# Attention heads mixed with tokens on the partitions, normed along the row and transposed back

## Chip, core and metric

The program runs on one core of one Trainium2 chip. Times are device microseconds of one execution. Of its engines four matter here: TensorE (PE; weight loads are shown apart as PEld), VectorE (DVE), ScalarE (ACT) and the queue of SyncE (SP) that issues the DMAs. Each works through its own list of instructions in the order written, and they meet through semaphores only.

## What is computed

One inference step of a trunk of two layers, for 512 prompt tokens and 32 decode tokens (544 columns in all), width 1024, in float32. A layer adds three residual branches: a mixer (four differential attention heads, four mLSTM heads, a short convolution, joined by `w_out`), a cross attention, and a SwiGLU. The change is in the attention heads of the mixer. Cut to what matters:

```
s = einsum('bqhcd,bkhcd->bchqk', q, k) * D_A**-0.5           # two score maps, c = 0, 1
p = softmax(where(visible, s + bias, -inf))
a = p[:, 0] - lam * p[:, 1]
o_a = einsum('bhqk,bkhv->bqhv', a, v)                         # 128 values per head and token
o_a = rmsnorm(o_a, g_att.reshape(H_A, DV_A)) * (1.0 - lam_init)   # over the 128 values of a head
x = x + concat([o_a, h_m, o_c]) @ w_out
```

## The kernel before

**Layout.** Activations lie feature-major: 128 features on the partitions, 544 tokens along the row. A projection is a product with a weight tile that DVE and ACT split into a high and a low part (`w_hi` on ACT at L1027, `w_lo` on DVE at L1227), three products for each 128 rows of the sum (L773, L775, L776). These projections are nearly all of PE's work.

**Order.** `build_layer` writes, for each layer, one list of steps that all engines walk; each engine does its own part of a step. In the attention stage a list of phases is woven with halves of projection tiles ("fillers", `ATT_FILL`, `TAIL_FILL`): a phase is a few attention steps, then a filler. There are 20 attention jobs, (head, i): i = 0 to 3 are blocks of 128 prompt tokens, i = 4 the 32 decode tokens. In phase n PE does `a_score` of job n (L931, L933, L934), `a_mix` of job n-3 (L954) and `a_prob` of job n-2 (L942, transposes of the probabilities), then its filler. DVE does `a_soft` of job n-1 (L1554 to L1557) and `a_score` of job n (L1544 frees the score banks, L1548 gives ACT its shift). ACT evacuates `a_mix` (L1149) and `a_prob` (L1141), splits a weight, and does `a_exp` of job n (L1133).

**A head's end.** When a head's last mix, that of its decode tokens, is done, a chain of steps norms it. In the same phase ACT squares the whole head (`f_square`, L1158), PE sums the squares of each token over the partitions with a product by ones (`f_sum`, L554, L555: five stationary operands, one column each), and DVE turns the sums into inverse roots by three Newton steps (L1326, L1327, L560 to L564). Two phases later PE spreads the roots over the partitions (`f_scale`, L814, L821: five products of a broadcast root with the identity, into work banks 3 and 2) and DVE multiplies head, gain and bank in place (L1567). ACT and DVE later split the head for `w_out` (`f_split`, L1167, L1570). The last head has no two phases: its `f_sum`, the first part of `out` tile 0, its `f_scale` and the next part follow one another after the last filler. The two mLSTM head tiles (4 and 5) go through the same steps in phases 0 to 5 and stay as they are.

**Banks.** Work bank 3 takes every `a_mix` and the 512 prompt columns of every `f_scale`. PE may write it again only when its reader has freed it: ACT after an `a_mix`, DVE after an `f_scale`. In a phase with an `f_scale`, `a_mix` comes just before it, so PE waits there for ACT's evacuation; the `a_mix` of the next phase waits for DVE's L1567. `a_score` writes banks 0 and 1, which DVE frees in L1544 of the job before.

**Products in float32** (scores, mixes, sums) show two PE instructions each in the trace; a transpose shows one.

Of the kernel before, what the change touches and what calls it, by code (L numbers as in the profile page):

```python
# [10 lines left out]
ALU = mybir.AluOpType  # L11
# [3 lines left out]
P = 128  # L15
# [18 lines left out]
EPS = 1e-6  # L34
# [63 lines left out]
def build_layer(l, units, tiles, early):  # L98
# [81 lines left out]
    for n in range(len(jobs) + 3):  # L180
        ph, behind = [], []
        if 1 <= n <= len(jobs):
            ph.append(("a_soft", jobs[n - 1]))
        if n < len(jobs):
            ph.append(("a_score", jobs[n]))
        if n >= 3:
            ph.append(("a_mix", jobs[n - 3]))
            if jobs[n - 3][1] == NQ:
                ph.append(("f_square", jobs[n - 3][0]))
                finish[n] = [("f_sum", jobs[n - 3][0])]  # L190
                scale[n + 2] = jobs[n - 3][0]
        if 2 <= n < len(jobs) + 2:
            ph.append(("a_prob", jobs[n - 2]))
        if n < len(jobs):
            ph.append(("a_exp", jobs[n]))
        if n in scale and scale[n] < H_A - 1 or n in (3, 5):
            ph.append(("f_scale", scale[n]))
        behind += finish.get(n, []) if n < len(jobs) + 2 else []
        if n < len(jobs) and jobs[n][1] == 0 and jobs[n][0]:
            behind.append(("a_turn", jobs[n][0]))  # L200
        phases.append((ph, behind))
# [62 lines left out]
def wide_norm(l, j):  # L264

    return j in (1, 2) or (l, j) == (1, 0)


def banks_of(l, kind, j):
    if kind in ("norm_sum", "norm") and wide_norm(l, j):  # L270
        return (3, 2) if kind == "norm_sum" else ()
    banks = {"norm_sum": (2,), "norm": (2, 3),
             "rows_last": (1,), "rows_carry": (2,), "rows_turn": (0,),
             "ml_score": (0, 1, 2, 3), "ml_turn": (0, 1, 2, 3), "ml_state": (0, 2), "ml_out": (1, 3),
             "a_turn": (2, 3), "a_score": (0, 1), "a_prob": (2,), "a_mix": (3,),
             "f_sum": (2,), "f_scale": (2, 3), "x_prob": (2,), "x_mix": (2, 3)}
    if kind == "x_score":
        return (job(j) % 2,)
    return banks.get(kind, ())


def job(j):

    return (NQ + 1) * j[0] + j[1]


class Plan:


    def __init__(self):  # L290
# [16 lines left out]


PLAN = Plan()
SUMS = [[step for step in steps if step[0] == "f_sum" or step[0] == "norm_sum" and not wide_norm(l, step[1])]  # L310
        for l, steps in enumerate(PLAN.steps)]
WIDE = [[step for step in steps if step[0] == "norm_sum" and wide_norm(l, step[1])] for l, steps in enumerate(PLAN.steps)]

# [20 lines left out]
def hybrid_streaming_encoder_step(nc, dram, out):  # L334
    ctx = ExitStack()
    with ctx:
        ctx.enter_context(nc.allow_non_contiguous_dma(reason="a few short rows of parameters and states"))

        def sb(name, shape, dt=F32):
            return ctx.enter_context(nc.sbuf_tensor(name, shape, dt))  # L340
# [33 lines left out]
        wcol = sb("wcol", [L_M, HC])  # L374
        m36 = sb("m36", [HC, 1])
        s_max = sb("s_max", [P, 3, 2])
        s_neg = sb("s_neg", [P, 3, 2])
        s_sum = sb("s_sum", [P, 3, 2])
        s_rec = sb("s_rec", [P, 3, 2])
# [14 lines left out]
        def region(name, shape, dt=F32, at=None):  # L394
            words = int(np.prod(shape[1:]))
            if at is None:
                at = top[0]
                top[0] += (words + 7) // 8 * 8
            assert at + words <= size, (name, at + words, size)
            return nc.alloc_sbuf_tensor_at(name, shape, dt, offset=base + 4 * at)  # L400
# [47 lines left out]

        s_a = region("s_a", [P, 3, 2, SEQ], at=at_m)
        aT = region("aT", [P, 2, SEQ], at=at_m + 6 * SEQ)  # L450

        top[0] = stage_b
        qc = region("qc", [P, 2, 2, T])
# [38 lines left out]
        class Signals:  # L492

            def __init__(self, l):
                def s(name):
                    return sem(f"{name}_{l}")
# [1 line left out]
                self.loads_in, self.rows_spread, self.root_ready, self.root_in = s("loads_in"), s("rows_spread"), s("root_ready"), s("root_in")  # L498
                self.xn_hi_s, self.xn_lo_s = s("xn_hi_s"), s("xn_lo_s")
                self.xg_hi_s, self.xg_lo_s = s("xg_hi_s"), s("xg_lo_s")  # L500
                self.sq_ready, self.sq_added, self.head_sq = s("sq_ready"), s("sq_added"), s("head_sq")
                self.pads_set, self.o_sig, self.biased = s("pads_set"), s("o_sig"), s("biased")
                self.ls_in, self.ls_out = s("ls_in"), s("ls_out")
                self.scan_done, self.carry_done = s("scan_done"), s("carry_done")
# [75 lines left out]
        def bank_read(e, l, kind, j, b):  # L580
            e.wait_ge(free[b], PLAN.fills[l, kind, j, b])
# [6 lines left out]
        with nc.Block() as block:  # L588
# [125 lines left out]
            def _(pe):  # L714
                mm, tp = nc.tensor.matmul, nc.tensor.transpose
                for l in range(DEPTH):
# [63 lines left out]
                    for kind, j in PLAN.steps[l]:  # L780
# [19 lines left out]
                                token_sums(pe, wk[2], ssum, ones[:, 0:1]).then_inc(full[2], 1)  # L800
                        elif kind == "norm" and wide_norm(l, j):
                            pass
                        elif kind in ("norm", "f_scale"):
                            if (l, kind, j) == (0, "norm", 0):
                                pe.wait_ge(p_c, 16)
# [138 lines left out]
                        elif kind == "a_mix":  # L944
# [6 lines left out]
                            for t in range(nt):  # L951
                                kk = min(P, nk - P * t)
                                v = vtok_a[:, r, t, :] if i < NQ else past_v[:, r, t, :] if t < 2 else vtok_a[0:DEC, r, NQ, :]
                                last = mm(wk[3][:, 0:m], v, aT[0:kk, job(j) % 2, m * t:m * t + m], start=(t == 0), stop=(t == nt - 1))  # L954
                            last.then_inc(full[3], 1)
                        elif kind == "f_sum":
                            pe.wait_ge(S.head_sq, FINISHED.index(j) + 1)
                            token_sums(pe, wk[2], sq[:, 0, :], ones[:, 0:1] if j < H_A else const[:, C_BLK:C_BLK + P:D_M]).then_inc(full[2], 1)
                        elif kind == "x_score":
                            (h, i), r = j, j[0] % 2  # L960
                            m, q0, _ = att_shape(i)
# [29 lines left out]
            def _(act):  # L991
# [19 lines left out]
                for l in range(DEPTH):  # L1011
# [42 lines left out]
                    for kind, j in PLAN.steps[l]:  # L1054
# [90 lines left out]
                        elif kind == "a_mix":  # L1145
                            (h, i) = j
                            m, q0, nk = att_shape(i)
                            bank_full(act, l, kind, j, 3)
                            af(att_o[:, h, q0:q0 + m], wk[3][:, 0:m], ACT.Copy).then_inc(free[3], 1)  # L1149
                        elif kind == "f_square":  # L1150
                            n = FINISHED.index(j)
                            if n:
                                bank_full(act, l, "f_sum", FINISHED[n - 1], 2)
                            if j < H_A:
                                bank_read(act, l, "a_mix", (j, NQ), 3)
                            else:
                                act.wait_ge(S.ml_h, j - 3)
                            af(sq[:, 0, :], head_tile(j), ACT.Square).then_inc(S.head_sq, 1)  # L1158
                        elif kind == "f_split":
                            if j == KORD[0]:  # L1160
# [33 lines left out]
            def _(dve):  # L1194
# [18 lines left out]
                for l in range(DEPTH):  # L1213
# [124 lines left out]
                    for kind, j in PLAN.steps[l]:  # L1338
# [210 lines left out]
                        elif kind == "a_soft":  # L1549
# [6 lines left out]
                            settle(v.tensor_scalar(s_a[0:m, p2, 1, 0:nk], s_a[0:m, p2, 1, 0:nk], s_rec[0:m, p2, 1:2], None, ALU.mult))  # L1556
                            v.scalar_tensor_tensor(out=s_a[0:m, p2, 0, 0:nk], in0=s_a[0:m, p2, 0, 0:nk], scalar=s_rec[0:m, p2, 0:1],  # L1557
                                                   in1=s_a[0:m, p2, 1, 0:nk], op0=ALU.mult, op1=ALU.add).then_inc(S.a_ready, 1)
                        elif kind == "f_sum":
                            bank_full(dve, l, kind, j, 2)  # L1560
                            roots(kind, j, DV_A if j < H_A else D_M, 1 if j < H_A else 2)
                        elif kind == "f_scale":
                            g = par[:, l, 24 + j:25 + j]
                            for b, (c0, c1) in ((3, (0, SEQ)), (2, (SEQ, T))):
                                bank_full(dve, l, kind, j, b)
                                x = head_tile(j)[:, c0:c1]
                                v.scalar_tensor_tensor(out=x, in0=x, scalar=g, in1=wk[b][:, 0:c1 - c0], op0=ALU.mult, op1=ALU.mult).then_inc(free[b], 1)  # L1567
                        elif kind == "f_split":
                            dve.wait_ge(S.xn_hi_s, KORD.index(j) + 1)
# [116 lines left out]
```

## Time and profile before

| what | value |
|---|---|
| median of 3 runs | 1816.23 us (1815.51 to 1817.39) |
| the profiled execution | 1819.76 us, of which the span of the trace is 1816.9 us |
| mean granted TensorE clock in it | 0.992 |
| PE busy | 1772.2 us, 98% of the span, 14360 instructions |
| weight loads (PEld) | 1700.2 us, 94% |
| DVE busy | 941.3 us, 52% |
| ACT busy | 592.4 us, 33% |
| DMA | 166.27 MB moved, mean 92 GB/s |
| attention stages, about | 170 to 312 us in layer 0, 1059 to 1201 us in layer 1 |

How to read it: times are counted from the start of the span. A line of the timeline is the start of an instruction (or of several merged ones), its length, engine, line of the kernel, operation, the tile written and the tiles read, the sizes, and in brackets the idle time of that engine just before, with what ended it. Instructions of one engine overlap by about a tenth of a microsecond, so the cost of an instruction in a row of them is the distance between two starts.

### The profile page before, as it was taken

Reading aid. Unit: us, or ns where it says so; the run is one execution under the profiler, and the core shown is the slowest. Engines: PE = TensorE matmul, PEld = TensorE weight load, DVE = VectorE, ACT = ScalarE, POOL = GpSimd, SP = SyncE. Lnnn points to the kernel's source line nnn. Section 1 sums busy time; section 2 is a strip of 40 time slices with the busy share of each in tenths; the row PEclk is TensorE's granted clock in tenths of the full one; section 3 lists DMA queues with packets and bytes.
Section 4 is the critical chain, followed back from the end, with each engine's and each line's share of the span. In section 5 each row is a group of like instructions: output and inputs, shape, how many; then the busy total and the mean of one; then the engine's idle time right before and its main releaser. Section 6 shows DMA issues by size and latency. Waiting matters only on the chain.

```text
span 1816.9 us, 33624 instructions
## 1 busy us (share of the span) xinstructions
PE 1772.2 (98%) x14360; PEld 1700.2 (94%) x14360; DVE 941.3 (52%) x2074; ACT 592.4 (33%) x1038; POOL 21.8 (1%) x22
## 2 busy tenths in 40 slices
PE   6999999999999999999999999999999999999996
PEld 6999889998899999999999988899879999999996
DVE  5675776544454434434565666745445443443344
ACT  4311445433342212212432134533334322222222
POOL 0100000000000000000001000000000000000000
PEclk9999999999999999999999999999999999999998
DMA  5222124224122322222332122342322232223232
GB/s 197 86 62 83 66 85 142 89 81 128 58 90 84 94 84 91 93 82 93 105 98 71 59 86 81 96 131 85 99 93 73 91 91 87 89 84 93 84 97 78
DMA packets 52346, 166.27 MB, mean 92 GB/s; under 512 B 6888, under 2 KB 9960, under 8 KB 51944
## 3 DMA queue, kind: packets, MB, share of 16 engines
q1 hardware_dynamic: 52200, 164.14, 28.2%
q8 instruction: 114, 1.87, 0.4%
q14 instruction: 32, 0.26, 0.0%
HBM read 152.92 MB, written 11.15 MB: 90 GB/s over the span
## 4 chain that ended last, share of the span: by engine, by line
PE 89%; DVE 6%; ACT 2%; issue 2%; DMA 0%; SPq 0%; DVEq 0%; ACTq 0%
PE proj L773 25%; PE proj L775 25%; PE proj L776 25%; PE work L967 2%; PE work L983 2%; PE work L954 1%; PE proj L763 1%; PE work L814 1%; PE proj L764 1%; PE proj L765 1%; DVE w_lo L1227 1%; DVE s_a L1544 1%; PE work L554 1%; PE work L931 1%; PE work L975 1%
## 5 line engine op out<-in xcount | busy, mean ns | idle before, releaser
L775 PE MATMUL proj<-xg_lo,w_hi 128*128 128x272 f32 x1664 | 447.0, 288 | 0.0
L776 PE MATMUL proj<-xg_hi,w_hi 128*128 128x272 f32 x1664 | 446.2, 286 | 0.0
L1227 DVE TENSOR_TENSOR w_lo<-raw,w_hi 128x1024 fp32r<-128x1024 f32 (+1 forms) x269 | 324.6, 1208 | 115.7 <-ACT w_hi L1027 114.8
L775 PE MATMUL proj<-xn_lo,w_hi 128*128 128x272 f32 x1376 | 374.5, 290 | 0.0
L776 PE MATMUL proj<-xn_hi,w_hi 128*128 128x272 f32 x1376 | 373.8, 290 | 0.0
L773 PE MATMUL proj<-xg_hi,w_lo 128*128 128x272 f32 x1664 | 344.9, 289 | 0.0
L1027 ACT ACTIVATE w_hi<-raw 128x1024 fp32r<-128x1024 f32 (+1 forms) x269 | 277.5, 1036 | 169.8 <-PE proj L776 169.0
L775 PEld LDWEIGHTS proj<-xg_lo,w_hi 128*128 128x128 f32 x1664 | 312.6, 188 | 0.0
L776 PEld LDWEIGHTS proj<-xg_hi,w_hi 128*128 128x128 f32 x1664 | 312.2, 188 | 0.0
L773 PE MATMUL proj<-xn_hi,w_lo 128*128 128x272 f32 x1376 | 296.7, 297 | 13.8 <-DVE w_lo L1203 10.3
L775 PEld LDWEIGHTS proj<-xn_lo,w_hi 128*128 128x128 f32 x1376 | 262.8, 191 | 0.0
L776 PEld LDWEIGHTS proj<-xn_hi,w_hi 128*128 128x128 f32 x1376 | 262.1, 191 | 0.0
L773 PEld LDWEIGHTS proj<-xg_hi,w_lo 128*128 128x128 f32 x1664 | 259.4, 188 | 0.4
L773 PEld LDWEIGHTS proj<-xn_hi,w_lo 128*128 128x128 f32 x1376 | 217.7, 191 | 19.1 <-DVE w_lo L1203 10.3
L775 PE MATMUL proj<-hid_lo,w_hi 128*128 128x272 f32 x704 | 189.5, 288 | 0.0
L776 PE MATMUL proj<-hid_hi,w_hi 128*128 128x272 f32 x704 | 189.2, 288 | 0.0
L1309 DVE TENSOR_TENSOR xT<-xT,proj 128x272 f32<-128x272 f32 x160 | 62.7, 434 | 235.4 <-PE proj L776 235.4
L773 PE MATMUL proj<-hid_hi,w_lo 128*128 128x272 f32 x704 | 146.0, 289 | 0.0
L775 PEld LDWEIGHTS proj<-hid_lo,w_hi 128*128 128x128 f32 x704 | 132.5, 188 | 0.0
L776 PEld LDWEIGHTS proj<-hid_hi,w_hi 128*128 128x128 f32 x704 | 132.3, 188 | 0.0
L773 PEld LDWEIGHTS proj<-hid_hi,w_lo 128*128 128x128 f32 x704 | 110.6, 189 | 0.0
L1052 ACT ACTIVATE hid_hi<-hid 128x544 fp32r<-128x544 f32 x44 | 29.0, 659 | 218.1 <-DVE hid L1318 218.1
(282 smaller groups left out, 1854.9 us busy)
## 6 DMA issues: line engine op xcount, KB each, us to landing
raw<-in_weights SPq DMA_DIRECT2D x270, 512.0 KB, 3.5
out_k_fm<-kh SPq DMA_DIRECT2D x8, 272.0 KB, 3.1
out_y_fm<-y SPq DMA_DIRECT2D x8, 272.0 KB, 2.4
out_p_att_v<-vtok_a SPq DMA_DIRECT2D x8, 256.0 KB, 2.0
out_mk_fm<-mkT SPq DMA_DIRECT2D x8, 256.0 KB, 3.9
xkT<-in_mem_kT SPq DMA_DIRECT2D x8, 256.0 KB, 3.1
xv<-in_mem_v SPq DMA_DIRECT2D x8, 256.0 KB, 3.7
out_p_mem_v<-mv SPq DMA_DIRECT2D x2, 1024.0 KB, 5.5
```

Of the source, the lines that this page charges most:

```text
L554: nc.tensor.matmul(bank[:, n * t:n * t + n], x[:, P * t:P * t + P], columns, start=True, stop=True)
L763: mm(o, xl[:, c], wh, start=first, stop=False)
L764: mm(o, xh[:, c], wl, start=False, stop=False)
L773: mm(pb[h][:, 0:HALF], wl, xh[:, a:b], start=first, stop=False)
L775: mm(pb[h][:, 0:HALF], wh, xl[:, a:b], start=False, stop=False)
L776: last = mm(pb[h][:, 0:HALF], wh, xh[:, a:b], start=False, stop=final)
L967: last = mm(wk[job(j) % 2][0:m, 0:N_MEM], qc[:, r, d, q0:q0 + m], mkT[:, 2 * h + d, :] if i < NQ else xkT[:, r, d, :], start=(d == 0), sto ...
L983: last = mm(wk[3][:, 0:SEQ], mv[:, t, c:c + P], pT[:, r, t, 0:SEQ], start=(t == 0), stop=(t == 1))
L1027: af(w_hi[:, n % NHL, 0:nt, :], raw[:, n % RAW, 0:nt, :], ACT.Copy).then_inc(split_hi, 1)
L1052: af(hid_hi[:, j % HID, :], hid[:, j % 2, :], ACT.Copy).then_inc(S.hid_hi_s, 1)
L1227: v.tensor_tensor(w_lo[:, s, 0:nt, :], raw[:, r, 0:nt, :], w_hi[:, s, 0:nt, :].bitcast(F32), ALU.subtract).then_inc(split_lo, 1)
L1309: v.tensor_tensor(xT[:, j, a:b], xT[:, j, a:b], proj[s][h][:, 0:HALF], ALU.add).then_inc(slot_free[s], 1)
```

## The change

A head is mixed with tokens on the partitions, and its norm is worked out along the row.

- `a_mix`: the two operands of the product change places. The bank then holds 128 (or 32) tokens on the partitions and the 128 values of the head along the row.
- Its evacuation on ACT is two instructions in place of one: a square of the bank that also sums along the row (into `att_ss`, with the squares themselves written to a scratch row), and the copy. Prompt blocks go to `att_o`, the decode block to a new tile `att_s`.
- `f_square` and PE's `f_sum` are gone for the four attention heads; `f_sum` also gives up its turn on bank 2.
- DVE's `f_sum` waits for the evacuation of the head's last mix, does the same chain to the inverse roots on the sums, and then multiplies the head's rows by their roots (one instruction on 128 x 512, one on 32 x 128) and signals `head_rows`.
- `f_scale` on PE is five transposes of the scaled rows, back to features on the partitions, into the same banks; on DVE it is one multiplication of each bank by the gain, written over the head.
- The order of the steps and of the fillers is as before.

```diff
@@ build_layer
             if jobs[n - 3][1] == NQ:
-                ph.append(("f_square", jobs[n - 3][0]))
                 finish[n] = [("f_sum", jobs[n - 3][0])]
@@ banks_of
+    if kind == "f_sum" and j < H_A:
+        return ()
@@ tensor
+                        elif kind == "f_scale" and j < H_A:
+                            pe.wait_ge(S.head_rows, j + 1)
+                            for t in range(NQ):
+                                last = tp(wk[3][:, P * t:P * t + P], att_o[:, j, P * t:P * t + P], ident)
+                            last.then_inc(full[3], 1)
+                            banks_free(pe, l, kind, j, [2])
+                            tp(wk[2][:, 0:DEC], att_s[:, j % 2, :], ident[0:DEC, 0:DEC]).then_inc(full[2], 1)
...
-                                last = mm(wk[3][:, 0:m], v, aT[0:kk, job(j) % 2, m * t:m * t + m], start=(t == 0), stop=(t == nt - 1))
+                                last = mm(wk[3][0:m, 0:DV_A], aT[0:kk, job(j) % 2, m * t:m * t + m], v, start=(t == 0), stop=(t == nt - 1))
...
-                        elif kind == "f_sum":
+                        elif kind == "f_sum" and j >= H_A:
@@ scalar, a_mix
-                            af(att_o[:, h, q0:q0 + m], wk[3][:, 0:m], ACT.Copy).then_inc(free[3], 1)
+                            af(sq[0:m, 1, 0:DV_A], wk[3][0:m, 0:DV_A], ACT.Square, accum_out=att_ss[0:m, h % 2, i:i + 1])
+                            rows_out = att_o[:, h, q0:q0 + m] if i < NQ else att_s[:, h % 2, :]
+                            af(rows_out, wk[3][0:m, 0:DV_A], ACT.Copy).then_inc(free[3], 1)
@@ vector
+                        elif kind == "f_sum" and j < H_A:
+                            bank_read(dve, l, "a_mix", (j, NQ), 3)
+                            v.tensor_scalar(ms[:, 0:NQ], att_ss[:, j % 2, 0:NQ], 1.0 / DV_A, EPS, ALU.mult, ALU.add)
+                            settle(v.tensor_scalar(ms[0:DEC, NQ:NQ + 1], att_ss[0:DEC, j % 2, NQ:NQ + 1], 1.0 / DV_A, EPS, ALU.mult, ALU.add))
+                            settle(inverse_root(v, settle, NQ + 1))
+                            x = att_o[:, j, 0:SEQ].rearrange("p (t d) -> p t d", t=NQ)
+                            v.tensor_tensor(x, x, root[:, 0:NQ, None].broadcast_to([P, NQ, DV_A]), ALU.mult)
+                            v.tensor_scalar(att_s[:, j % 2, :], att_s[:, j % 2, :], root[0:DEC, NQ:NQ + 1], None, ALU.mult).then_inc(S.head_rows, 1)
...
+                                if j < H_A:
+                                    v.tensor_scalar(x, wk[b][:, 0:c1 - c0], g, None, ALU.mult).then_inc(free[b], 1)
+                                    continue
                                 v.scalar_tensor_tensor(out=x, in0=x, scalar=g, in1=wk[b][:, 0:c1 - c0], op0=ALU.mult, op1=ALU.mult).then_inc(free[b], 1)
```

## Rows read from the trace of the kernel before

**Rows 1.** Windows, attention stage of layer 0: length, busy time per engine, clock, DMA.

```profile
170.00:312.00 142.00, 137.26 (x1090) 122.48 (x1090) 99.58 (x318) 65.50 (x171) 0.00 (x0) 1.00 0.30 97
```

**Rows 2.** Waits of PE in that stage: total us, times, longest us.

```profile
PE work L814 <- ACT att_o L1149: 1.9, 4, 0.7
```

**Rows 3.** Timeline of PE around the end of head 0.

```profile
219.81 0.95 PE L554 MATMUL work<-ones,sq 128*128 128x1 f32 x8
...
220.84 1.13 PE L931 MATMUL work<-kh,qh 64*128 64x512 f32 x4
...
225.92 0.63 PE L933 MATMUL work<-past_kT,qh 64*32 64x256 f32 x4 [0.32 <-issue]
...
227.86 1.16 PE L814 MATMUL work<-const,root 128*128 128x128 f32 x8 [0.28 <-ACT att_o L1149]
...
229.28 0.52 PE L773 MATMUL proj<-xn_hi,w_lo 128*128 128x272 f32 x2
...
233.69 0.60 PE L942 MATMUL work<-const,s_a 128*128 128x128 f32 x4
234.04 0.50 PE L773 MATMUL proj<-xn_hi,w_lo 128*128 128x272 f32 x2
```

**Rows 4.** Timeline of ACT at the end of head 0 and before its `f_scale`.

```profile
216.73 0.20 ACT L1149 ACTIVATE att_o<-work 128x32 f32<-128x32 f32 x1 [3.34 <-PE work L954]
217.02 0.66 ACT L1158 ACTIVATE sq<-att_o 128x544 f32<-128x544 f32 x1
217.58 0.26 ACT L1141 ACTIVATE aT<-work 128x128 f32<-128x128 f32 x1
...
227.46 0.19 ACT L1133 ACTIVATION_READ_ACCUMULATOR s_a<-s_a,s_neg 128x1 f32 x1
227.56 0.26 ACT L1149 ACTIVATE att_o<-work 128x128 f32<-128x128 f32 x1
```

**Rows 5.** Timeline of PE: decode mix of head 0, decode score of the cross attention.

```profile
215.73 0.63 PE L954 MATMUL work<-aT,past_v 128*128 128x32 f32 x4
...
387.93 1.05 PE L967 MATMUL work<-xkT,qc 128*32 128x256 f32 x4
```

**Rows 6.** Groups by line and form, whole span: busy us, mean ns, idle before.

```profile
L1133 ACT ACTIVATE s_a<-s_a,s_neg 128x512 f32<-128x512 f32 x16 | 11.4, 715 | 15.5 <-DVE s_neg L1548 15.5
L1556 DVE TENSOR_SCALAR s_a<-s_a,s_rec 32x288 f32<-32x288 f32 x8 | 2.9, 358 | 0.3
L1299 DVE TENSOR_TENSOR ybuf<-ybuf,rstd 128x512 f32<-128x512 f32 x4 | 2.8, 692 | 0.1
```

**Rows 7.** Timeline of DVE at the end of head 0.

```profile
218.82 1.23 DVE L1227 TENSOR_TENSOR w_lo<-raw,w_hi 128x1024 fp32r<-128x1024 f32 x1 [0.58 <-ACT w_hi L1027]
220.94 0.16 DVE L1326 TENSOR_SCALAR ms<-work 128x4 f32<-128x4 f32 x1 [0.89 <-PE work L555]
...
223.09 0.16 DVE L1554 RECIPROCAL s_rec<-s_sum 128x2 f32<-128x2 f32 x1
```

**Rows 8.** Timeline of DVE at the end of head 1.

```profile
248.46 0.79 DVE L1241 TENSOR_TENSOR kh<-proj,rstd 128x272 f32<-128x272 f32 x2 [2.75 <-PE proj L776]
249.40 0.16 DVE L1326 TENSOR_SCALAR ms<-work 128x4 f32<-128x4 f32 x1
```

**Rows 9.** Timeline of DVE at the end of head 2.

```profile
275.79 1.22 DVE L1227 TENSOR_TENSOR w_lo<-raw,w_hi 128x1024 fp32r<-128x1024 f32 x1 [0.22 <-ACT w_hi L1027]
277.21 0.16 DVE L1326 TENSOR_SCALAR ms<-work 128x4 f32<-128x4 f32 x1 [0.20 <-PE work L555]
```

**Rows 10.** Timeline of PE: mix after head 2's scale, last filler, head 3's scale.

```profile
289.24 0.94 PE L954 MATMUL work<-aT,vtok_a 128*128 128x128 f32 x6 [0.28 <-DVE att_o L1567]
...
301.66 0.38 PE L768 MATMUL proj<-mem_hi,w_lo 128*128 128x256 f32 x1 [0.19 <-DVE w_lo L1227]
...
308.14 1.13 PE L814 MATMUL work<-const,root 128*128 128x128 f32 x8
```

**Rows 11.** Timeline of DVE ahead of head 3's roots.

```profile
302.88 1.23 DVE L1227 TENSOR_TENSOR w_lo<-raw,w_hi 128x1024 fp32r<-128x1024 f32 x1 [1.27 <-ACT w_hi L1027]
```

More of the change, by code:

```diff
@@ L309 @@
 PLAN = Plan()
-SUMS = [[step for step in steps if step[0] == "f_sum" or step[0] == "norm_sum" and not wide_norm(l, step[1])]
+SUMS = [[step for step in steps if step[0] == "f_sum" and step[1] >= H_A or step[0] == "norm_sum" and not wide_norm(l, step[1])]
         for l, steps in enumerate(PLAN.steps)]
@@ L376, in hybrid_streaming_encoder_step @@
         s_max = sb("s_max", [P, 3, 2])
+        att_ss = sb("att_ss", [P, 2, NQ + 1])
         s_neg = sb("s_neg", [P, 3, 2])
@@ L450, in hybrid_streaming_encoder_step @@
         aT = region("aT", [P, 2, SEQ], at=at_m + 6 * SEQ)
+        att_s = region("att_s", [DEC, 2, DV_A], at=at_m + 8 * SEQ)
         top[0] = stage_b
@@ L500, in __init__ @@
                 self.xg_hi_s, self.xg_lo_s = s("xg_hi_s"), s("xg_lo_s")
-                self.sq_ready, self.sq_added, self.head_sq = s("sq_ready"), s("sq_added"), s("head_sq")
+                self.sq_ready, self.sq_added, self.head_sq, self.head_rows = s("sq_ready"), s("sq_added"), s("head_sq"), s("head_rows")
                 self.pads_set, self.o_sig, self.biased = s("pads_set"), s("o_sig"), s("biased")
@@ L953, in _ @@
                                 v = vtok_a[:, r, t, :] if i < NQ else past_v[:, r, t, :] if t < 2 else vtok_a[0:DEC, r, NQ, :]
-                                last = mm(wk[3][:, 0:m], v, aT[0:kk, job(j) % 2, m * t:m * t + m], start=(t == 0), stop=(t == nt - 1))
+                                last = mm(wk[3][0:m, 0:DV_A], aT[0:kk, job(j) % 2, m * t:m * t + m], v, start=(t == 0), stop=(t == nt - 1))
                             last.then_inc(full[3], 1)
-                        elif kind == "f_sum":
+                        elif kind == "f_sum" and j >= H_A:
                             pe.wait_ge(S.head_sq, FINISHED.index(j) + 1)
-                            token_sums(pe, wk[2], sq[:, 0, :], ones[:, 0:1] if j < H_A else const[:, C_BLK:C_BLK + P:D_M]).then_inc(full[2], 1)
+                            token_sums(pe, wk[2], sq[:, 0, :], const[:, C_BLK:C_BLK + P:D_M]).then_inc(full[2], 1)
                         elif kind == "x_score":
@@ L1153, in _ @@
                                 bank_full(act, l, "f_sum", FINISHED[n - 1], 2)
[L1154 to L1157, printed above, removed]
+                            act.wait_ge(S.ml_h, j - 3)
                             af(sq[:, 0, :], head_tile(j), ACT.Square).then_inc(S.head_sq, 1)
@@ L1558, in _ @@
                                                    in1=s_a[0:m, p2, 1, 0:nk], op0=ALU.mult, op1=ALU.add).then_inc(S.a_ready, 1)
+                        elif kind == "f_sum" and j < H_A:
[6 more added lines that the diff above has]
+                            v.tensor_scalar(att_s[:, j % 2, :], att_s[:, j % 2, :], root[0:DEC, NQ:NQ + 1], None, ALU.mult).then_inc(S.head_rows, 1)
                         elif kind == "f_sum":
                             bank_full(dve, l, kind, j, 2)
-                            roots(kind, j, DV_A if j < H_A else D_M, 1 if j < H_A else 2)
+                            roots(kind, j, D_M, 2)
                         elif kind == "f_scale":
```

## The prediction

> **What bounds the kernel now.** I read the totals by engine first, then the windows by stage, then the waits of PE, and last the timelines of three engines side by side around each place that the change touches. In the attention stage of layer 0 PE is busy 137.26 of 142 us at a granted clock of 1.00 [rows 1]; layer 1's stage shows the same numbers to a tenth. So each microsecond taken off PE seems worth one. The waits say otherwise at just the places that matter: the largest group is PE waiting, before the product that spreads the roots (`f_scale`), for ACT to evacuate the mix in front of it, four times and 1.9 us in each layer [rows 2]. Head 0's end shows the pattern: between `f_sum` and `f_scale` PE stops at 225.92 for 0.32 us, until DVE has freed the score banks, and at 227.86 for 0.28 us, until ACT's copy of 227.56 ends [rows 3, 4]. There DVE and ACT set the time, and PE time saved ahead of them turns into waiting. I therefore walk the chain head by head.
>
> **The change part by part.** Per layer:
>
> PE loses four `f_sum`, each 220.84 - 219.81 = 1.03 us [rows 3]. `f_scale` was ten instructions in 229.28 - 227.86 = 1.42 us; it becomes five transposes. Four transposes took 234.04 - 233.69 = 0.35 us, so five take 0.44, and with 0.1 for the odd fifth form 0.54: saved 0.88. Bounds: five at the 0.14 of the old ten save 0.72, five at 0.09 save 0.98.
>
> The swapped mix costs PE nothing for prompt blocks (128 columns loaded, 128 moved, before and after). For decode tokens 128 loaded and 32 moved become 32 loaded and 128 moved. Four instructions of the first kind lasted until 216.29, 0.14 each (160 columns, 0.88 ns a column); four with 32 loaded and 256 moved took 0.245 each, up to the next at 388.91 (288 columns, 0.85 ns) [rows 5]. Columns loaded and moved cost alike, so I take no change; ends for the six: -0.4 us (half the price) to +0.6 (the 0.245).
>
> ACT gains a square with a row sum in front of each copy. With the copy's 0.26 us, overlaps of 0.09 and a sum read that delays the next by 0.10 [rows 4] that is X = 0.27. Ends: 0.17 (no sum read) and 0.73 (from the exponential of 512 columns with its sum, 0.715 [rows 6]); the nearest row is the copy of the same bank. The Trainium skill (ScalarE: Activation LUTs, What ACT_TABLE_LOAD costs) gives 186 ns + 0.833 ns a column without pointer operands, less 93 ns of overlap, so 0.20 for the square; with the same 0.10 an estimate of X = 0.30, by which the sum below would shrink by 0.2 us a layer. This trace's copy, 0.26, is a little below that page's 0.29, and I keep the trace. Where nothing waits X is hidden under the 3 us filler of each phase; where bank 3 is awaited it is exposed.
>
> DVE's chain of a head's end took 2.15 us from its first instruction at 220.94 to the next work at 223.09 [rows 7]. It grows by Y: the last root must settle (0.12), the row scaling of 512 (0.692 less 0.08 of overlap) and that of 32 x 128 (below the 0.358 of 288 columns, say 0.28, less 0.08) [rows 6], so Y = 0.93. Ends: 0.73 without the small one, 1.6 if the scaling by a repeated column ran at half the speed of its row. DVE no longer waits for PE's sums.
>
> The removed `f_square` was 0.66 us on ACT; for the last mix of a head the next ACT work starts 0.27 + 0.17 after the copy's old start of 216.73 instead of at 217.58: 0.41 earlier [rows 4].
>
> Now the places, in order.
> - The two mLSTM `f_scale` wait for the evacuation of a mix: 2 X later, -0.54.
> - Head 0. The weight split `w_lo` that precedes the chain waited 0.58 for ACT; it comes 0.41 earlier, at 218.41, and the chain starts at 219.56 instead of 220.94 (0.89 of that was waiting for the sums) [rows 7]. With Y, DVE's next work comes 1.38 - 0.93 = 0.45 earlier. So do the free score banks, the exponentials and ACT's copy, which X puts back: PE's `f_scale` starts 0.18 earlier, not 1.03. With 0.88: +1.06.
> - Head 1. DVE evacuates `kh` just before the chain and is free at 249.17; the chain started at 249.40 [rows 8]. So DVE is 0.93 - 0.23 = 0.70 late, `f_scale` 0.97 late, and the 0.88 saved leave -0.09.
> - Head 2. `w_lo` comes 0.41 earlier, DVE is free at 276.52 instead of starting at 277.21 [rows 9]: 0.24 late. `f_scale` itself would still gain, but the mix behind it already waits 0.28 for DVE to empty bank 3 [rows 10], and that comes 0.24 - 0.04 later: -0.20. The gain of `f_scale` goes into this wait.
> - Head 3, after the last filler. The 0.19 wait for `w_lo` at 301.66 goes [rows 10], for its ACT half is 0.3 earlier; `f_sum` goes, 1.03. PE arrives at `f_scale` at 306.92 instead of 308.14. DVE, free at 304.03 after its split (1.23 less 0.08 behind 302.88 [rows 11]), needs 2.15 + 0.93 + 0.08 until the rows are scaled, 307.2: 0.28 of new wait. With 0.88: +1.82. Behind it come projections that do not need head 3 for several microseconds, so this is kept.
>
> Sum: -0.54 + 1.06 - 0.09 - 0.20 + 1.82 = 2.05 us a layer, 4.1 us in two. Of 7.6 us a layer taken off PE 5.6 become waiting. The profiled execution took 1819.76 us with 2.9 outside its span of 1816.9; nothing outside the span changes, and it would take 1815.7. The runs have their median 3.5 us lower, at 1816.23; taken off that, **1812.1 us**.
>
> Ends of the unknowns, each alone: X enters six times (two mLSTM scales, heads 0 twice, 1 and 2 once), so 0.73 makes the sum -0.7 and 0.17 makes it 2.65; Y enters four times, 1.6 makes it -0.6, 0.73 makes it 2.85; the transposes' price three times, 1.6 to 2.35; the decode mix four times, +0.6 makes it -0.35 and -0.4 makes it 3.65. In whole microseconds of the program: from 1.4 slower to 7.3 faster.
>
> At the small moves nothing waits: no DMA is touched, the queues of SP and POOL keep their lists, and SP's loads of the next past keys wait for the same mix as before. Behind DVE's new wait for a head's last evacuation stand `a_soft` and `a_score`, but that evacuation is over 2 us before DVE gets there.
>
> **The rivals.**
> - *PE bounds throughout* and all of 4 x (1.03 + 0.88) = 7.6 us a layer lands: 1816.2 - 15.3 = 1800.9. For it: 137.26 of 142 [rows 1]. Against: the waits of [rows 3, 10] stand right behind the places where PE gains. 6%.
> - *DVE is nowhere earlier.* If ACT has other work where the square of the head was, heads 0 and 2 are as late as head 1 (0.70): -0.09 and -0.66, with the rest a sum of 0.44, 0.9 us: 1815.3. For it: ACT's list is tight between the evacuation and the split. Against: 0.58 and 0.22 of DVE's idle time there are waits for that very split [rows 7, 9]. 38%, with all cases between -3.6 and +3.6 us.
> - *Slower: the row scaling on DVE.* It lies on the way to `a_score` for heads 0 to 2 and to `f_scale` for head 3, with 4 x price. From Y = 1.44 on nothing is gained; at Y = 1.9 (the 512 columns in 1.66 us instead of 0.69) the sum is -1.83, 3.7 us slower: 1819.9. Nothing in the trace shows a repeated column to cost that. 6%.
> - *ACT must change tables* between exponential and square, in front of each mix. The square of 217.02 follows the copy 0.29 us behind with nothing between, in the midst of a stage of exponentials [rows 4], so I give it 2%. The Trainium skill (ScalarE: Activation LUTs, Table sets: the hidden batching unit) has functions grouped in sets, does not list the square among the fillers in every set that it names, and puts a switch at 2.7 us; two of them in X would be an estimate of 30 us a layer lost. The trace shows none in this stage.
>
> **How the numbers follow.** This kernel's measurement tells about 0.2% (3.6 us) from no change, so the borders are 1812.6 and 1819.9; my forecast lies just on the fast side of the first. Forecast 48% (its own range 1809 to 1812.6) and the first rival 6% make faster 0.54; the second makes same 0.38; the others, slower 0.08. The range leaves out the first rival and the last two: 1807 to 1816.5.
>
> **What would show it.** The stage of 170 to 312 loses about 60 PE instructions and 2 us; PE's busy time in it falls by 7 to 8 us, its idle time rises from 4.7 to 10. The wait before the decode `a_score` grows from 0.32 to 0.9 behind head 0 (0.32 + 1.03 - 0.45) and to 2.0 behind head 1 (+ 0.70). Between DVE's first root instruction and the next `a_soft` lie 3.1 us; square and sum read stand 0.27 in front of each copy; head 3's `f_scale` waits 0.3 for the scaled rows. The forecast is wrong if PE does not wait longer after `f_sum` than before (then 1801), or if the square or the row scaling takes twice my price.

## The result and the profile after

The changed kernel takes 1818.59 us (median of 20 runs, 1814.41 to 1821.22) against 1815.83 of the kernel before (20 runs, 1812.99 to 1819.02): ratio 1.0015, interval 1.0009 to 1.0022. It is 2.8 us slower, where 4.1 us faster was forecast: 0.15%, under the 0.2% that the prediction took as its border of no change, but outside its range. The profiled execution took 1818.63 us with a span of 1816.0 and a mean granted clock of 0.989.

Windows of the changed kernel first: both attention stages, and slices of 5 us inside them (columns as in [rows 1]).

```profile
170.00:312.00 142.00, 132.75 (x983) 116.18 (x982) 100.95 (x322) 66.72 (x207) 0.00 (x0) 0.95 0.30 91
250.00:255.00 5.00, 3.05 (x21) 2.27 (x21) 4.33 (x12) 2.32 (x8) 0.00 (x0) 0.82 0.23 60
255.00:260.00 5.00, 5.00 (x22) 5.00 (x23) 1.61 (x7) 1.14 (x4) 0.00 (x0) 0.50 0.11 45
280.00:285.00 5.00, 2.61 (x21) 2.02 (x20) 4.79 (x12) 2.95 (x10) 0.00 (x0) 0.90 0.08 6
285.00:290.00 5.00, 5.00 (x23) 4.60 (x23) 4.79 (x14) 2.28 (x6) 0.00 (x0) 0.50 0.47 130
290.00:295.00 5.00, 5.00 (x42) 5.00 (x41) 1.70 (x3) 2.91 (x7) 0.00 (x0) 0.92 0.34 129
1059.00:1201.00 142.00, 132.55 (x1034) 115.59 (x1033) 103.04 (x325) 67.24 (x207) 0.00 (x0) 0.99 0.31 97
1140.00:1145.00 5.00, 3.08 (x25) 2.56 (x23) 4.33 (x13) 1.69 (x7) 0.00 (x0) 0.91 0.00 0
1145.00:1150.00 5.00, 4.96 (x31) 4.31 (x29) 3.19 (x11) 1.88 (x7) 0.00 (x0) 0.75 0.36 108
```

The last column but two is the granted clock, as a share of the full 2.4 GHz. It was 1.00 in layer 0's stage before [rows 1], and in layer 1's too:

```profile
1059.00:1201.00 142.00, 137.25 (x1091) 122.47 (x1091) 99.72 (x317) 65.52 (x171) 0.00 (x0) 1.00 0.31 97
```

Now it is 0.95 in layer 0's, and the slices show where: from about 253 and from about 284 us PE works at 0.50, the lower level of 1.2 GHz, for some 6.8 us each (the shares missing from 1.00 add up to 3.4 us of full clock, twice). Layer 1 has one shorter fall, 1.7 us of full clock.

PE around the first of these places, the timeline behind head 1:

```profile
249.09 0.29 PE L778 MATMUL proj<-xn_lo,w_hi 128*128 128x272 f32 x1
249.21 0.29 PE L779 MATMUL proj<-xn_hi,w_hi 128*128 128x272 f32 x1
251.41 0.63 PE L943 MATMUL work<-past_kT,qh 64*32 64x256 f32 x4 [1.91 <-DVE s_max L1553]
...
253.61 1.12 PE L809 MATMUL work<-const,att_o 128*128 128x128 f32 x4 [0.54 <-ACT att_o L1161]
254.66 0.31 PE L812 MATMUL work<-const,att_s 32*128 32x32 f32 x1
254.90 0.82 PE L776 MATMUL proj<-xn_hi,w_lo 128*128 128x272 f32 x2
255.52 0.43 PE L778 MATMUL proj<-xn_lo,w_hi 128*128 128x272 f32 x1
255.75 0.43 PE L779 MATMUL proj<-xn_hi,w_hi 128*128 128x272 f32 x1
```

The decode `a_score` waits 1.91 us for DVE to free the score banks, `f_scale` another 0.54 us for ACT, and then the projections follow each other every 0.23 us instead of every 0.12 to 0.13 as ahead of the wait. The clock is already down when `f_scale` starts, here and behind head 2, whose `f_scale` starts at 284.31; two short windows just ahead of it:

```profile
253.25:253.60 0.35, 0.00 (x0) 0.00 (x0) 0.30 (x2) 0.35 (x4) 0.00 (x0) 0.50 0.00 0
283.98:284.30 0.32, 0.00 (x0) 0.00 (x0) 0.28 (x2) 0.32 (x4) 0.00 (x0) 0.50 0.00 0
```

The waits of PE in that stage, in groups (total us, times, longest):

```profile
PE work L943 <- DVE s_max L1553: 4.2, 3, 1.9
PE work L809 <- ACT att_o L1161: 1.9, 3, 0.8
PE work L824 <- ACT att_o L1161: 1.2, 2, 1.0
PE work L941 <- DVE s_max L1553: 0.9, 2, 0.7
PE work L809 <- DVE att_s L1575: 0.6, 1, 0.6
```

The first group, 0.73, 1.91 and 1.58 us at heads 0, 1 and 2, was 0.32 us at head 0 before [rows 3]. Its source is DVE's chain, whose rows answer to [rows 7]; then ACT's evacuation and PE's `f_scale` at head 0, which answer to [rows 4] and [rows 3].

```profile
216.83 0.16 DVE L1570 TENSOR_SCALAR ms<-att_ss 128x4 f32<-128x4 f32 x1
...
219.08 0.69 DVE L1574 TENSOR_TENSOR att_o<-att_o,root 128x512 f32<-128x512 f32 x1
219.69 0.27 DVE L1575 TENSOR_SCALAR att_s<-att_s,root 32x128 f32<-32x128 f32 x1
219.88 0.14 DVE L1563 RECIPROCAL s_rec<-s_sum 128x2 f32<-128x2 f32 x1
```

```profile
224.25 0.19 ACT L1143 ACTIVATION_READ_ACCUMULATOR s_a<-s_a,s_neg 128x1 f32 x1
224.35 0.25 ACT L1159 ACTIVATE sq<-work 128x128 f32<-128x128 f32 x1
224.50 0.19 ACT L1159 ACTIVATION_READ_ACCUMULATOR sq<-work 128x1 f32 x1
224.60 0.26 ACT L1161 ACTIVATE att_o<-work 128x128 f32<-128x128 f32 x1
```

```profile
224.91 0.66 PE L809 MATMUL work<-const,att_o 128*128 128x128 f32 x4 [0.54 <-ACT att_o L1161]
225.50 0.24 PE L812 MATMUL work<-const,att_s 32*128 32x32 f32 x1
225.67 0.52 PE L776 MATMUL proj<-xn_hi,w_lo 128*128 128x272 f32 x2
```

The chain takes 3.05 us, the square with its read 0.25, `f_scale` 225.67 - 224.91 = 0.76.

A kernel's time also holds falls of the clock that the change can't have caused. The first two lines are the kernel before, the third is the changed one: a fall ahead of layer 0's attention that one profile has and the other hasn't, worth 3.2 us (the first attention job comes at 177.5 us in one and at 174.3 in the other).

```profile
145.00:155.00 10.00, 10.00 (x56) 9.21 (x56) 1.35 (x6) 0.67 (x3) 0.00 (x0) 0.66 0.19 54
1035.00:1045.00 10.00, 10.00 (x69) 9.38 (x68) 2.65 (x10) 1.75 (x7) 0.00 (x0) 0.83 0.17 54
```

```profile
145.00:155.00 10.00, 10.00 (x82) 9.38 (x81) 3.63 (x12) 3.46 (x8) 0.00 (x0) 1.00 0.19 54
```

So beside the medians I compare the attention stages alone: the start of the same DVE instruction (`s_neg`, one per attention job, and at the end the first `xT` of the residual) in two kernels, counted from the first job. Differences to the kernel before in us, plus is later, layer 0 / layer 1; the kernels beside the changed one are the experiments below:

| up to | changed | fill | scale_mm | chain6 | root_late | root_a | root_c |
|---|---|---|---|---|---|---|---|
| both mLSTM scales | 0.50 / 0.50 | 0.49 / 0.51 | 0.48 / 0.50 | 0.00 / -0.02 | 0.48 / 0.51 | 0.51 / 0.50 | -0.02 / -0.01 |
| head 0's end | -0.44 / -0.43 | -0.44 / -0.43 | 0.22 / 0.25 | 0.00 / -0.04 | -1.48 / -1.47 | -1.46 / -1.48 | -2.25 / -2.24 |
| head 1's end | 2.64 / 0.78 | -0.19 / -0.16 | 2.12 / 2.18 | 4.50 / 2.87 | -2.84 / -2.82 | -2.81 / -2.81 | -3.60 / -3.58 |
| stage's end | 3.34 / -0.36 | -1.35 / -1.32 | 4.35 / 4.27 | 6.29 / 4.92 | -2.67 / -2.65 | -5.14 / -5.15 | -5.62 / -5.60 |

Where the clock is 1.00 the two layers agree within some hundredths. Up to head 0's end the changed kernel is where the forecast has it, nearly; at head 1 it loses 3.08 us in layer 0 and 1.21 in layer 1. Over both layers its stages end 3.34 - 0.36 = 3.0 us later, about the 2.8 us of the medians.

### The profile page after: what moved, and what is told of

Read it like the earlier page. It is cut to its first block, busy times and chain, and to the rows that moved or that the text cites. A ratio compares the mean times of both kernels' runs of the same rounds, so it can differ in the third digit from the quotient of the medians.

```text
span 1816.0 us, 33456 instructions
## 1 busy us (share of the span) xinstructions
PE 1761.5 (97%) x14240; PEld 1685.5 (93%) x14240; DVE 947.5 (52%) x2090; ACT 595.6 (33%) x1110; POOL 21.8 (1%) x22
## 4 chain that ended last, share of the span: by engine, by line
PE 88%; DVE 6%; ACT 3%; issue 2%; DMA 0%; SPq 0%; DVEq 0%; ACTq 0%
PE proj L776 25%; PE proj L778 24%; PE proj L779 24%; PE work L977 2%; PE work L993 2%; PE work L964 1%; DVE w_lo L1236 1%; PE proj L766 1%; PE proj L767 1%; PE proj L768 1%; ACT w_hi L1037 1%; DVE s_a L1553 1%; PE work L941 1%; PE work L985 1%; PE work L916 1%
```

## The experiments

My theory was now that the waits of PE behind heads 1 and 2, forecast at their right length, let the granted clock fall. The rivals: that the falls are chance and the terms of the sum are off; and that not the waits but the transposes behind them cost the clock. Against the transposes of `f_scale` the trace above speaks already, as the clock is down before the first of them.

**fill.** PE gets work ahead of the wait, where `f_sum` stood, and nothing else changes. DVE frees the score banks when it did, so PE only comes to them later and waits less.

```diff
+ elif kind == "f_sum" and j in (1, 2):        # PE
+     banks_free(pe, l, kind, j, [3])
+     for _ in range(6):
+         mm(wk[3][:, 0:P], ident, ident, start=True, stop=True)
```

> The changed kernel with PE work put into the wait: at the place where f_sum stood, heads 1 and 2 only, PE multiplies the identity with itself six times into work bank 3 (12 instructions, about 1.4 us by 0.88 ns a column), which the next mix overwrites. Nothing else changes; the wait before the decode a_score was 1.91 us (head 1) and 1.58 us (head 2), so the added work should fit into it. Theory 'clock': the long waits let the granted clock fall to 1.2 GHz behind heads 1 and 2 (seen at 254 to 260 and 285 to 291 us, 0.95 in the stage of layer 0); with PE busy there the clock stays at 1.00 in 170 to 312 and the time falls by about 5 us, to 1813. Theory 'waits': the shortfall against the forecast is the waiting itself, and the falls of the clock are chance, as those at 145 to 155 and 1035 to 1045 us of the kernel before; then the time stays within 1 us of 1818.6.

Measured: 1814.06 us (11 runs), 0.9985 of the kernel before, interval 0.9976 to 0.9994. Windows and, below, the added products of head 1, up to the next score at 247.47, and PE's wait:

```profile
170.00:312.00 142.00, 134.75 (x1055) 118.33 (x1050) 103.59 (x325) 67.18 (x207) 0.00 (x0) 1.00 0.32 97
1059.00:1201.00 142.00, 134.75 (x1044) 118.41 (x1043) 101.92 (x322) 67.18 (x207) 0.00 (x0) 1.00 0.31 98
```

```profile
246.04 1.50 PE L969 MATMUL work<-const 128*128 128x128 f32 x12
...
252.82 0.63 PE L943 MATMUL work<-past_kT,qh 64*32 64x256 f32 x4 [0.58 <-issue]
```

More work makes the kernel 4.5 us faster. Against the changed kernel the stages end 4.69 and 0.96 us earlier, all of it behind head 0, where the table's rows are the same. The 'waits' theory falls: DVE sets the same moment in both kernels, and PE has no more useful time in one than in the other.

**fill3.** Half of that work: `range(3)`.

> The kernel 'fill' with half of its added PE work: three products of the identity instead of six in front of the decode a_score of heads 1 and 2 (0.7 us instead of 1.4), so that PE's waits there become about 1.2 and 0.9 us, between 1.91 and 1.58 (nothing added, 1818.6 us) and 0.5 (six, 1814.1 us). Theory 'clock by the length of the wait': part of the falls come back, time between 1814 and 1818, spread from run to run larger than with six. Rival, 'any PE work just ahead of a_score holds the clock, whatever wait is left': 1814 as with six, clock 1.00 in both attention stages.

Measured: 1813.85 us (11 runs, up to 1817.56), ratio 0.9991, interval 0.9982 to 1.0, not to be told from six. The profile has one fall left, behind head 2 of layer 0, where the wait is the shorter one, 0.91 us with 0.81 at `f_scale` behind it; behind head 1 the clock holds after 1.25 us. In layer 1 the same two waits, 1.25 and 0.90 us, have no fall.

```profile
254.47 0.63 PE L943 MATMUL work<-past_kT,qh 64*32 64x256 f32 x4 [1.25 <-DVE s_max L1557]
...
282.06 0.63 PE L943 MATMUL work<-past_kT,qh 64*32 64x256 f32 x4 [0.91 <-DVE s_max L1557]
```

```profile
280.00:285.00 5.00, 3.28 (x27) 2.69 (x26) 4.75 (x13) 3.14 (x11) 0.00 (x0) 0.94 0.02 2
285.00:290.00 5.00, 5.00 (x32) 4.60 (x31) 4.79 (x14) 2.62 (x7) 0.00 (x0) 0.72 0.43 131
```

The rival's 'clock 1.00 in both stages' is not met, the spread upward is the theory's, the medians can't decide.

**scale_mm.** The transposes of `f_scale` become products with the identity.

```diff
- last = tp(wk[3][:, P * t:P * t + P], att_o[:, j, P * t:P * t + P], ident)
+ last = mm(wk[3][:, P * t:P * t + P], att_o[:, j, P * t:P * t + P], ident, start=True, stop=True)
... (the fifth, into bank 2, in the same way)
```

> The changed kernel with the five transposes of f_scale replaced by float32 products with the identity (two PE instructions each, same result). By the old ten instructions of f_scale, 1.42 us, against 0.76 for the transposes in the changed kernel's trace, PE works 0.66 us longer at eight places. Theory 'transposes': it is the transposes right behind the wait that do not hold the clock; with products the granted clock stays at 1.00 in the stage of layer 0, and of 1818.6 about 5 us go and 6 x 0.66 = 4 come: 1817 to 1818. Theory 'clock by waits': the wait alone lets the clock fall, the falls stay, 1822 to 1823. Theory 'waits': also 1822, whatever the clock does.

Measured: 1823.44 us, ratio 1.004, interval 1.0027 to 1.0052: 0.4 us above the 1822 to 1823 of the two theories that go by the waits, 5.4 above the transposes' 1817 to 1818. The same wait behind head 1 has a fall behind it in both layers, and so has the one of 1.59 us behind head 2, four falls where the changed kernel has three:

```profile
254.28 0.63 PE L943 MATMUL work<-past_kT,qh 64*32 64x256 f32 x4 [1.91 <-DVE s_max L1553]
```

```profile
255.00:260.00 5.00, 4.98 (x25) 4.32 (x26) 3.91 (x12) 3.07 (x12) 0.00 (x0) 0.66 0.32 105
1145.00:1150.00 5.00, 4.52 (x25) 3.86 (x25) 4.22 (x14) 2.55 (x8) 0.00 (x0) 0.66 0.36 105
```

The Trainium skill (TensorE: Matmul & The Clock Gate, Part 4: PE-mode transpose) says that the full clock doesn't engage for transposes. No run here tests that by itself, and it does not decide here: without any transpose in `f_scale` the falls stay. The transposes of `a_prob`, between the wait and `f_scale`, are in all these kernels, also in the kernel before, at a clock of 1.00.

**chain6.** The kernel before, with its products of `f_sum` and `f_scale`, and a longer wait.

```diff
- inverse_root(v, settle, n).then_inc(S.root_ready, 1)
+ inverse_root(v, settle, n, 6 if kind == "f_sum" and j in (1, 2) else 3).then_inc(S.root_ready, 1)
... (`inverse_root` takes the number of Newton steps)
```

> The kernel before with three more Newton steps in DVE's root chain, heads 1 and 2 only (same roots, about 0.6 us a step, 1.8 us a head). PE's wait before the decode a_score grows from 0.31 and 0.45 us to about 2.1 and 2.2, while f_sum's products still stand in front of it and the ten products of f_scale behind it. Theory 'waits': +1.8 us at four places less what later waits swallow: 1820 to 1823, clock of the attention stages 1.00. Theory 'clock': falls to 1.2 GHz appear behind heads 1 and 2 in this kernel too, each of 3 us: 1823 to 1832, with a clock of 0.95 to 0.98 in 170 to 312.

Measured: 1825.83 us (4 runs, 1823.39 to 1831.09), ratio 1.0058, interval 1.0038 to 1.0077. The profile is of the slowest of the four; the two fastest, 1823.39 and 1823.56, lie near the border of the two theories. Its waits in the stage of layer 0 and two slices:

```profile
PE work L933 <- DVE s_max L1544: 4.4, 2, 2.2
```

```profile
255.00:260.00 5.00, 4.09 (x24) 3.34 (x24) 4.33 (x13) 2.17 (x6) 0.00 (x0) 0.71 0.34 96
260.00:265.00 5.00, 5.00 (x26) 4.94 (x26) 1.10 (x5) 1.15 (x4) 0.00 (x0) 0.61 0.02 9
```

None of the change is in it, and the falls come with the wait: at head 1 of layer 0 it is 1.80 us late by the wait and 4.50 once the fall is over. Two such waits could cost 3.6 us a layer; the stages end 6.29 and 4.92 us later. Behind head 2 of layer 0, after the longest wait of 2.25 us, the clock stayed at 1.00, and behind the same wait in layer 1 it fell (0.71 in the slice from 1180): a wait of this length does not always bring the fall.

**root_late.** DVE frees the score banks first and works out the roots after.

```diff
  ph.append(("a_score", jobs[n]))
+ if n >= 4 and jobs[n - 4][1] == NQ:
+     ph.append(("f_sum", jobs[n - 4][0]))
...
- finish[n] = [("f_sum", jobs[n - 3][0])]
```

> The changed kernel with DVE's f_sum of heads 0 to 2 moved behind DVE's a_score of the next phase, so that the score banks are freed before the 3.05 us of the root chain and the row scaling; f_scale stays where it is, a phase later. PE's wait before the decode a_score (0.73, 1.91, 1.58 us for heads 0, 1, 2) should go to under 0.3. Theory 'waits': only the waits are gained, 4.2 us a layer less what a later w_lo costs: 1811 to 1815, and the clock of the stage is no matter. Theory 'clock': the falls of the clock in the attention stages go too, with about 5 us more: 1806 to 1810, granted clock 1.00 in 170 to 312 and 1059 to 1201. Against both: w_lo of the filler comes up to 3 us later and PE waits for it instead, then 1816 or more.

Measured: 1808.24 us (1807.27 to 1808.41), ratio 0.9957, interval 0.9943 to 0.9971. The waits behind heads 0 to 2 are gone, but one of 1.92 us has come elsewhere, and a fall with it, in the same way in layer 1:

```profile
282.46 1.13 PE L965 MATMUL work<-vtok_a,aT 128*128 128x128 f32 x6 [1.92 <-DVE att_o L1586]
```

```profile
280.00:285.00 5.00, 3.08 (x19) 2.88 (x18) 3.70 (x8) 2.47 (x10) 0.00 (x0) 0.81 0.50 107
285.00:290.00 5.00, 5.00 (x38) 4.83 (x37) 1.95 (x2) 2.39 (x9) 0.00 (x0) 0.85 0.39 122
```

It is another instruction, waiting for another step, on DVE's multiplication by the gain, which now stands behind a weight split. The table puts the stages 2.67 and 2.65 us ahead of the kernel before; 6.0 and 2.3 us ahead of the changed kernel. The rest of the 7.8 us to the kernel before lies outside the stages: this profile has no fall at 145 to 155 and 1035 to 1045 us, where runs of the kernel before differ (1813.29 us at a mean clock of 0.995, 1819.09 at 0.992). So the time is the 'clock' theory's, but not its clock of 1.00.

**root_a.** In root_late, that multiplication is moved ahead of the split.

```diff
+ if n in scale and scale[n] < H_A - 1:
+     ph.append(("f_scale", scale[n]))
  if n < len(jobs):
      ph.append(("a_exp", jobs[n]))
- if n in scale and scale[n] < H_A - 1 or n in (3, 5):
+ if n in (3, 5):
```

> The kernel 'root_late' (1808.24 us) with f_scale of heads 0 to 2 moved ahead of f_split and of the weight split in the list of its phase; PE's order stays, DVE's multiplication by the gain comes before them. In root_late the mix behind head 2's f_scale waited 1.9 us for that multiplication, and the clock fell behind it at 281 to 288 and 1166 to 1171 us. Theory 'clock': the wait goes, and with it both falls (0.81, 0.85 and 0.71, 0.95 of 5 us slices, about 1.7 us each): 1803 to 1805, clock 1.00 in both stages. Theory 'waits': only the 1.9 us, and part of it comes back as a wait for w_lo: 1805 to 1807. Rival: w_lo becomes late by the 0.9 us of the multiplication at three heads, 1808 to 1810.

Measured: 1805.52 us, ratio 0.9944, interval 0.9931 to 0.9956; the wait for `att_o` is 0.16 us, the clock 1.00 in both stages:

```profile
170.00:312.00 142.00, 135.75 (x1047) 118.90 (x1046) 103.00 (x326) 68.60 (x210) 0.00 (x0) 1.00 0.33 104
1059.00:1201.00 142.00, 135.77 (x1050) 119.72 (x1049) 100.95 (x313) 70.44 (x209) 0.00 (x0) 1.00 0.32 101
```

The stages end 2.5 us earlier than in root_late, more than the wait of 1.92: about what the 'clock' theory has for wait and fall together (1.9 + 1.7 less what is swallowed). The clock is that theory's, while the median is half a us above its range, in that of 'waits'; the stages decide between them, as the median holds what falls elsewhere.

**root_b.** The chain goes behind the weight split as well, and `f_scale`, ahead of the splits as in root_a, a phase later.

```diff
  ph.append(("a_exp", jobs[n]))
+ if n >= 4 and jobs[n - 4][1] == NQ:
+     ph.append(("f_sum", jobs[n - 4][0]))
...
- finish[n] = [("f_sum", jobs[n - 3][0])]
- scale[n + 2] = jobs[n - 3][0]
+ scale[n + 3] = jobs[n - 3][0]
...
```

> The changed kernel with DVE's f_sum of heads 0 to 2 behind the a_score and the weight split of the next phase, and f_scale yet a phase later than in root_late, ahead of f_split and of the weight split. The waits that root_late has left (0.87 us for w_lo and 0.6 twice for the scaled rows a layer, 1.9 for the mix behind head 2's f_scale) should all go: 1802 to 1804, clock 1.00. Rival: the chain now delays the evacuation of the filler's tile and the next a_soft by up to 3 us, and the wait comes back at a_prob or at the scores: 1806 to 1810.

Measured: 1807.91 us, ratio 0.9966, interval 0.9952 to 0.998; stages 3.02 and 2.94 us ahead. The rival holds in kind: the waits come back, in both layers the longest 2.1 us at `f_scale`, and the clock falls behind it, to 0.89 and 0.77 in the slices from 280 to 290 and to 0.79 and 0.87 in those from 1165 to 1175.

```profile
PE work L812 <- ACT att_o L1164: 2.5, 3, 2.1
PE work L944 <- DVE s_max L1556: 2.0, 3, 1.1
```

**fill_nosq.** X, the square and row sum on ACT, priced by leaving them out of fill; the sums of squares are a constant.

```diff
- af(sq[0:m, 1, 0:DV_A], wk[3][0:m, 0:DV_A], ACT.Square, accum_out=att_ss[0:m, h % 2, i:i + 1])
+ nc.gpsimd.memset(att_ss[:], 128.0)           # once, at the start
```

> The kernel 'fill' without ACT's square and row sum in front of each evacuation of a mix; the sums of squares are a constant instead, so the heads are not normed by their own values. It prices X, 0.27 us at six places of a layer in the forecast. Theory of the forecast: 6 x 0.27 x 2 = 3.2 us go, 1814.1 to 1810.9, of which 0.5 a layer before the two mLSTM f_scale. Rival, 'X is exposed only at the two mLSTM scales, and hidden or swallowed by later waits at the heads': 1.0 us goes, 1813.0.

Measured: 1808.12 us, 5.9 less than fill in the medians. In the stages it is 1.28 and 1.30 us a layer (their ends 2.63 and 2.62 ahead of the kernel before, against 1.35 and 1.32): 0.50 before the mLSTM scales, about 0.8 at the heads, 2.6 us in all where the forecast's term was 3.2 and the rival's 1.0. The other 3.3 us of the medians lie outside the stages: this profile has no fall at 145 to 155 and 1035 to 1045 us, where fill's has 0.83 twice.

**root_c.** In root_a, the same square is taken from the copy, after the bank is free; everything is computed.

```diff
- af(sq[0:m, 1, 0:DV_A], wk[3][0:m, 0:DV_A], ACT.Square, accum_out=att_ss[0:m, h % 2, i:i + 1])
  af(rows_out, wk[3][0:m, 0:DV_A], ACT.Copy).then_inc(free[3], 1)
...
  # a_prob, behind its evacuation to aT:
+ if job(j):
+     square(divmod(job(j) - 1, NQ + 1))       # waits for the copy, squares its rows
... (DVE's chain waits for the last square of the head)
```

> The kernel 'root_a' (1805.5 us) with the square and row sum of each mix taken off the way of the bank: ACT first copies the mix out, frees bank 3, evacuates the next probabilities, and only then squares the rows from the copy. Everything is computed. Theory 'X is exposed': what 'fill_nosq' gained by leaving the squares out, 1.3 us a layer by the shift of the stage's end against 'fill' (0.51 of it before the two mLSTM f_scale), comes here too: the attention stage 2.6 us shorter over both layers, 1802 to 1804. Rival, 'the square only moves': it now delays the weight split w_hi behind it by the same 0.27 us, which PE or DVE waits for in its place: 1805 to 1806.

Measured: 1804.23 us (6 runs), ratio 0.9935, interval 0.9922 to 0.9949. Against root_a the stages end 0.48 and 0.45 us earlier, between the two: the 0.51 of the mLSTM scales comes whole, what the heads gained is lost again at later waits. Its median is the lowest of all, 14.4 us below the changed kernel, with every step of the change in it; its runs (1802.60 to 1805.24) overlap those of root_a (1803.34 to 1806.70), and it is the stages that tell the two apart.

## Why the prediction was wrong

Per layer in us, plus is a gain:

| step | forecast | fill, clock 1.00 | changed, layer 0 / 1 |
|---|---|---|---|
| mLSTM scales (2 X) | -0.54 | -0.50 | -0.50 / -0.50 |
| head 0 | +1.06 | +0.93 | +0.94 / +0.93 |
| head 1 | -0.09 | -0.26 | -3.08 / -1.21 |
| heads 2 and 3 | +1.62 | +1.16 | -0.70 / +1.14 |
| sum | 2.05 | 1.33 | -3.34 / +0.36 |

**The step that failed** is head 1's and head 2's: the forecast let DVE be late, saw that PE would wait, and charged only the lateness. The waits that it wrote down were about right (0.9 and 2.0 us forecast behind heads 0 and 1, 0.73 and 1.91 measured; for head 2, 1.58, it wrote none), and so was Y (3.1 us of chain, 3.05 measured) and X's length (0.27, 0.25 measured). But "clock 1.00" of [rows 1] was taken as given for a stage in which 5.6 us of work a layer were to become waiting. Fill shows that this is where the time went, 4.69 and 0.96 us in the traces and 4.5 in the medians, which also hold the falls outside the stages; chain6, root_late and root_b show the same fall behind waits of other kinds. Over the attention stages of the eleven profiles PE waits sixteen times for 1.58 us or longer (up to 2.25), and behind fourteen of these waits, within 2.5 us of their end, the clock falls; of the 28 waits between 0.87 and 1.25 us one has a fall behind it. No other fall stands in these stages. Of the shares of clock missing from the slices, 6.8 and 1.7 us, some 0.6 to 0.7 became time; the rest cost nothing, presumably because it lay under waits that were there anyway, which is not shown. Over the 20 runs the time goes with the clock: 1820.58 us in the middle of the three with a mean clock of 0.986, 1814.41 in the one with 0.992, which suggests that the falls do not all come in every run.

The Trainium skill (TensorE: Matmul & The Clock Gate, A second HAM failure mode: psum-queue depth-cycling) tells of a kernel in which frequent short idle times of PE between groups of matmuls make the clock go back and forth, and puts the loss down to falling and coming back. The traces agree, for single waits: 0.50 behind waits of 1.91 and 1.58 us, 1.00 in the same places once these are shortened. It should have been a rival in the prediction.

**The term that was mis-sized** is the transposes: 0.54 us forecast, 0.76 measured. Four took 0.59 from the first to the fifth's start, not 0.35: at head 0 the steps between the starts are 0.16, 0.11, 0.11 and 0.20, the last of them in front of the fifth, which has a wait for bank 2 of its own; the fifth's 0.17 us up to the next product was 0.1. The 0.35 of [rows 3] was misread: the four transposes there start 0.11 apart too, and only the step to the next product, 0.03, brings their mean down to 0.09, while that product then takes 0.21 to its successor instead of 0.13. The misreading and the steps together are 0.22 at each of heads 0, 1 and 3. Head 3's wait for the scaled rows was 0.6 instead of 0.28 (the fifth line of the waits), so that 0.66 + 0.3 stands against the 0.72 between 2.05 and 1.33; heads 0 and 1 lost 0.13 and 0.17 of their 0.22. With the clock held, two layers give 2.7 us instead of 4.1 (fill's stages); fill's median is 1.9 us below the kernel before, and the 0.8 between stays open.

**The rivals.** PE bounding throughout did not come: PE's idle time in the stage of layer 0 rose from 4.7 to 9.25 us, near the forecast 10 by luck, as the busy time beside it holds work at half the clock; fill, at 1.00, has 7.25 and 2.9 of added products, 10.1. *DVE is nowhere earlier* gave a range in which the time lies, but not its reason: behind head 0's chain DVE's next `s_neg` comes 0.52 us earlier against the one before it, behind head 1's 0.65 later (forecast 0.45 and 0.70). No switch of ACT's tables shows: the square follows the exponential's read in 0.10 us, and neither trace has a table load between 83 and 360 us. The row scaling took 0.61 us up to the next instruction, its forecast price, so the slower rival named the right side for the wrong reason. What X costs when exposed, 2.6 us over both layers, is a fifth less than the forecast's 3.2.

**What stays open**: why a wait of the same length brings the fall in one place and not in another (1.58 us behind head 2 of the changed kernel: a fall in layer 0, none in layer 1; 2.25 us in chain6: none in layer 0, a fall in layer 1; 0.91 us in fill3's layer 0: a fall, 1.25: none), and where the falls at 145 and 1035 us come from, which no experiment touched. No wait of PE of half a microsecond or more stands in the 12 us ahead of those: in the kernel before they begin in or just behind a row of products only 64 columns wide (L847, L850, L863, from 145.55 and 1035.83 us), which the changed kernel has as well, once with the fall and once without.

## What to carry to other kernels

Where PE is the bound, work taken off it can turn into waiting for the next engine in line, and here such a wait had two prices: its length, and what PE did after it at the lower clock; read the granted clock in fine slices behind every wait that a change makes longer. Let an engine free what PE waits for first, and do the long chain after: here moving one step of DVE's list gave more than the whole change had promised. Compare stages, not only medians, when the clock also falls in places that the change does not touch.

## What the hardware did that I had not expected

- Fourteen of sixteen waits of PE of 1.58 to 2.25 us were followed by 3.4 or 6.8 us at 1.2 GHz (changed kernel, scale_mm, chain6, root_late, root_b), and one of 0.91 us (fill3); in the changed kernel the projections' start-to-start then went from 0.13 to 0.23 us.
- 1.4 us of products that nobody reads, at four places ahead of such waits, made the changed kernel 4.5 us faster (fill).
- Transposes of 128 x 128 start 0.11 us apart in a row, before and after the change; the four behind a wait took 0.15 us in the mean, with the first step (0.16) and the last (0.20) the longer ones.
